# Fourteen row transfers moved from the SyncE queue to the ScalarE queue

### Which function is being tuned?

```python
xn = rms_norm(x, norm_g)
proj = xn @ w_in            # x_lru, z_lru, q, k, v, z_gla, a_lo, gate_logits
# branch A: causal conv -> RG-LRU scan -> times silu(z_lru) -> @ w_lru_o
# branch B: for each chunk
S_new = exp(b_last) * S + einsum('bhsd,bhsv->bhdv', k * exp(b_last - b), v)
o     = att @ v + (q * exp(b)) @ S
# merge: sigmoid(gA) * yA + sigmoid(gB) * yB, @ w_out, + x, rms_norm
```

### Which lines change?

The row transfers are issued by ScalarE, on its own DMA queue. The first two are issued ahead of the square root of block 6, and each later one, `load_rows(j)`, directly behind the copy `rows_hi(j-1)`. Their waits are the same. SyncE keeps the weights: it issues the tiles of v, then one further tile, waits for the last of the key tiles (`kt_lo`), issues the masks and then seven weight tiles with nothing between them.

```diff
@@ SyncE
-            def load_rows(j):
-                half, tt = M_ITEMS[j]
-                if j < ROWS:
-                    sp.wait_ge(s["kT_done"], HEADS)
-                    sp.wait_ge(s["w_ok"], KT - 2)
-                else:
-                    sp.wait_ge(s["row_lo"], j - ROWS + 1)
-                sp.dma_start(rowraw[:, j % ROWS], t["x_rows"][tt][:, half * 512:(half + 1) * 512]).then_inc(s_row[j % ROWS], 16)
...
-            for m in range(N_V, N_V + 6):
+            for m in range(N_V, N_V + VT):
                 load(m)
-            load_rows(0)
-            load_rows(1)
-            load(N_V + 6)
-            load(N_V + 7)
-            for j in range(len(M_ITEMS)):
-                if j >= ROWS:
-                    load_rows(j)
-                if j == PT - 1:
-                    sp.wait_ge(s["kt_lo"], PT)
-                    sp.dma_start(lmask[:, :, :], t["level_masks"]).then_inc(s["mask_in"], 16)
-                if j >= PT - 1:
-                    load(N_V + VT + j - PT + 1)
+            load(N_V + VT)
+            sp.wait_ge(s["kt_lo"], PT)
+            sp.dma_start(lmask[:, :, :], t["level_masks"]).then_inc(s["mask_in"], 16)
+            for m in range(N_V + VT + 1, N_V + VT + PT + 1):
+                load(m)
@@ ScalarE
+            def load_rows(j):
+
+                half, tt = M_ITEMS[j]
+                if j < ROWS:
+                    act.wait_ge(s["kT_done"], HEADS)
+                    act.wait_ge(s["w_ok"], KT - 2)
+                else:
+                    act.wait_ge(s["row_lo"], j - ROWS + 1)
+                act.dma_start(rowraw[:, j % ROWS], t["x_rows"][tt][:, half * 512:(half + 1) * 512]).then_inc(s_row[j % ROWS], 16)
...
+            load_rows(0)
+            load_rows(1)
             input_root(KT - 2)
             keys_hi(0)
             values_out(0)
             rows_hi(0)
             keys_hi(1)
             rows_hi(1)
+            load_rows(2)
             values_out(1)
             keys_hi(2)
             r_tanh(KT - 1)
             i_tanh(KT - 1)
             values_out(2)
             rows_hi(2)
+            load_rows(3)
             keys_hi(3)
             decay(KT - 1)
             rows_hi(3)
+            load_rows(4)
...
             rows_hi(6)
+            load_rows(7)
...
             rows_hi(7)
+            load_rows(8)
             level_exp(0)
             rows_hi(8)
+            load_rows(9)
             rows_hi(9)
+            load_rows(10)
             m_store(0)
             m_store(2)
```

More of the change, by code:

```diff
@@ L1059, in _ @@
             rows_hi(3)
+            load_rows(4)
             keys_hi(4)
             rows_hi(4)
+            load_rows(5)
             input_root(KT - 1)
@@ L1065, in _ @@
             rows_hi(5)
+            load_rows(6)
             keys_hi(6)
             rows_hi(6)
+            load_rows(7)
             def level_exp(l):
@@ L1087, in _ @@
             rows_hi(10)
+            load_rows(11)
             values_turned(2)
@@ L1091, in _ @@
             rows_hi(11)
+            load_rows(12)
             level_exp(4)
             rows_hi(12)
+            load_rows(13)
             level_exp(5)
```

### Where does the old version spend its time?

The page is one execution under the profiler, slowest core; times in us unless marked ns, Lnnn a source line. Parts: engine busy times, 40 slices in busy tenths (PEclk is TensorE's granted clock), DMA queues, the critical chain, the costliest instruction groups (busy, mean ns, idle before and its releaser), DMA issues.

```text
span 424.8 us, 6392 instructions; the slowest of 8 cores (419.6 to 424.8 us)
## 1 busy us (share of the span) xinstructions
PE 391.7 (92%) x2622; PEld 365.2 (86%) x2622; DVE 244.3 (58%) x387; ACT 202.5 (48%) x271; POOL 99.7 (23%) x56
## 2 busy tenths in 40 slices
PE   1787999999999999999999999999569999999994
PEld 1574999999999999999999999988458898589994
DVE  3499526897775767586476857637326530253312
ACT  3782337279651496821987316883343112310031
POOL 0262030060632003602027000585223200000000
PEclk9999999999999999999999999999959999998998
DMA  7996023035233343161432418823864077899001
GB/s 192 325 316 209 3 62 115 35 103 159 99 91 120 100 134 123 33 183 46 95 122 99 149 37 232 209 75 58 206 201 150 0 198 251 241 324 368 14 2 52
DMA packets 21246, 58.75 MB, mean 138 GB/s; under 512 B 2304, under 2 KB 7424, under 8 KB 21216
## 3 DMA queue, kind: packets, MB, share of 16 engines
q1 hardware_dynamic: 21216, 58.33, 46.0%
HBM read 56.69 MB, written 1.64 MB: 137 GB/s over the span
## 4 chain that ended last, share of the span: by engine, by line
PE 56%; DVE 13%; ACT 13%; DMA 8%; issue 5%; POOL 3%; SPq 0%; DVEq 0%; ACTq 0%
PE ps L507 20%; PE ps L481 9%; PE ps L482 8%; PE ps L483 8%; DMA raw<-in_w_tiles 5%; PE ps L750 3%; DMA rowraw<-in_x_rows 3%; DVE xc L1276 2%; POOL wlo L430 2%; DVE ti L1311 2%; PE ps L690 1%; ACT tr L931 1%; ACT asq_early L946 1%; DVE sq L1172 1%; PE ps L560 1%
## 5 line engine op out<-in xcount | busy, mean ns | idle before, releaser
L481 PE MATMUL ps<-xa,whi 128*128 128x344 f32 x288 | 93.9, 326 | 3.9 <-DVE kown L1241 2.1
L482 PE MATMUL ps<-xa,whi 128*128 128x344 f32 x288 | 91.9, 319 | 0.0
L483 PE MATMUL ps<-xa,wlo 128*128 128x344 f32 x288 | 91.9, 319 | 0.0
L507 PE MATMUL ps<-xn,raw 128*128 128x136 f32 x640 | 78.2, 279 | 0.0
L507 PEld LDWEIGHTS ps<-xn,raw 128*128 128x128 f32 x640 | 76.8, 190 | 0.2
L481 PEld LDWEIGHTS ps<-xa,whi 128*128 128x128 f32 x288 | 54.1, 188 | 5.9 <-DVE kown L1241 2.9
L482 PEld LDWEIGHTS ps<-xa,whi 128*128 128x128 f32 x288 | 54.0, 188 | 0.4 <-issue 0.4
L483 PEld LDWEIGHTS ps<-xa,wlo 128*128 128x128 f32 x288 | 54.1, 188 | 0.0
L430 POOL TENSOR_TENSOR wlo<-raw,whi 128x1024 fp32r<-128x1024 f32 x12 | 31.1, 2590 | 69.2 <-ACT whi L836 69.2
L1276 DVE SCALAR_TENSOR_TENSOR xc<-xbuf,vec,xc 128x1024 f32<-128x1024 f32 (+1 forms) x48 | 38.5, 872 | 0.0
L481 PE MATMUL ps<-xa,rowhl 128*128 128x512 f32 x56 | 24.1, 430 | 7.6 <-ACT xf L982 7.6
(11 more groups left out here) (211 smaller groups left out, 714.6 us busy)
## 6 DMA issues: line engine op xcount, KB each, us to landing
raw<-in_w_tiles SPq DMA_DIRECT2D x72, 512.0 KB, 6.7
lraw<-in_w_tiles SPq DMA_DIRECT2D x16, 512.0 KB, 9.2
xraw<-in_x_prefix SPq DMA_DIRECT2D x4, 896.0 KB, 14.9
rowraw<-in_x_rows SPq DMA_DIRECT2D x14, 256.0 KB, 3.9
graw<-in_w_gates SPq DMA_DIRECT2D x8, 128.0 KB, 3.2
xraw<-in_x_own SPq DMA_DIRECT2D x1, 544.0 KB, 5.7
xf<-in_x_own SPq DMA_DIRECT2D x1, 544.0 KB, 7.7
out_y<-xf SPq DMA_DIRECT2D x2, 272.0 KB, 2.6
```

The lines of the kernel that those rows point to most:

```text
L481: pe.matmul(dst, wh, mh, start=first, stop=False)
L482: pe.matmul(dst, wh, ml, start=False, stop=False)
L483: return pe.matmul(dst, wl, mh, start=False, stop=last)
L507: ins = pe.matmul(ps[:, bank, c0:c0 + OWN], w[:, k, :], operand[:, k, :], start=k == 0, stop=k == KT - 1)
```

### How fast was the old version?

| what | value |
|---|---|
| time, median of 3 runs | 437.76 us (427.36 to 437.83) |
| profiled execution, its own time | 426.56 us |
| its span, slowest core | 424.8 us |
| TensorE matmul busy | 391.7 us (92%) |
| VectorE busy | 244.3 us (58%) |
| ScalarE busy | 202.5 us (48%) |
| GpSimd busy | 99.7 us (23%) |
| share of row transfers in the chain that ended last | 3% |
| the 14 row transfers, issue to landing, median | 3.9 us |
| bytes moved | 58.75 MB, mean 138 GB/s |

### What did the forecast say?

TensorE was taken to bound the kernel nearly everywhere, with one hole at item 7. From the quickest run, 427.36 us, a gain of 1.5 weighed against a loss of 2.4 gave about 1 us lost: 428.5 us, range 423 to 438.

### What happened to the run time?

The kernel now needs 1.3% more time.

The kernel got slower. The changed kernel's runs took 434.51 us at the median (432.41 to 436.51, 4 runs) beside 432.56 us for the kernel before (426.67 to 437.83, 4 runs); the ratio is 1.0127, with a 95% interval of 1.0102 to 1.0152, or about 5.4 us.

A forecast was written before the change was run, and what follows sets the result against it.

The forecast's parts named there:

- Where the end is set, and by what: M stage, item 7 of TensorE: starts at 311.30 us because the first half's store stands behind the copy of row 9.
- Three transfers in series replace two, row 7 issued near 295.4 us: Rows 7 to 9: one in flight instead of two, row 7 issued hardly earlier than before.
- The sum: Start of the store before item 7: 295.4 us + 3 row transfers + 3 x 0.64 us, against 310.49 before.
- A contended row takes 5.2 us: Rows 7 to 9 sharing with the weight burst: 5.2 us each, store at 312.9 us, a loss of 2.4 us.
- The sharing: Contended row of 256 KB: gets a third of 199 GB/s beside the weight tiles, so 3.9 us for its bytes.
- the latency as a constant: Contended row: 1.3 us of latency remain, from 2.6 us at least less 1.3 for the bytes.
- About 1 us lost, by weighing a gain of 1.5 against a loss of 2.4: Whole kernel: leaned to the contended case, about 1 us lost; within 2% given 0.83.
- The uncontended case: Rows 7 to 9 at the median of 3.9 us each: store at 309.0 us, a gain of 1.5 us.
- At most 7 us to be had from faster rows: M stage: TensorE busy 7.68 of 15 us, so about 7 us is the most faster rows can give.
- Rows 10 to 13 have slack, and the tiles aren't wanted sooner: After rows 7 to 9: later rows have slack, and weight tiles aren't wanted until the stage is over.

### Why the prediction missed

The main cause of the slowdown is the burst of weight tiles that the change let loose, met by rows that now travel one at a time. SyncE had issued one 512 KB tile behind each row; with the rows gone from its program it issued seven within 5 us, just ahead of rows 8 and 9. These took 10.02 and 6.64 us to land on the slowest core, the store that frees the banks for item 7 began at 315.77 us in place of 310.49, and the time rose by 1.27% (1.02 to 1.52%). With the meter put back alone, rows still on ScalarE's queue, row 8 and row 9 took 5.90 and 2.84 us. The store began at 310.7 and 310.0 us in the median core of two profiles, against 315.6 and 316.0 for the changed kernel and 309.0 for the kernel before. The median span of the dies whose mean clocks were 0.969 or more came back to 422.8 us, against 429.5 for the changed kernel and 422.0 for the kernel before. The timed ratios of that kernel to the kernel before contradict each other (0.984 and 1.014), so this rests on the spans of 3, 4 and 10 dies, on the store and on the row times. With the tiles held back altogether the rows took 2.94 and 3.24 us and the span fell to 417.0 us.

- *Where the end is set, and by what.* Right. It is TensorE's wait at item 7 (the first of the second half of the stage, which needs the banks of the first) for the store behind the copy of row 9; the time moved with it in every run, but for three cores of the kernel with the tiles held back and the rows on ScalarE, whose end a later row set.
- *Three transfers in series replace two, row 7 issued near 295.4 us.* Right in kind: 295.25 us, and rows 8 and 9 issued 0.03 us behind the landing of the row before. The sum put three copies of 0.64 us, 1.9 us, between the transfers and the store. The next row did not wait for the copy to end, and only 0.6 us came on top of the three transfers, which made the forecast 1.3 us too late and hid a part of the error below.
- *A contended row takes 5.2 us: 1.3 us of latency, and 3.9 us in which two bytes of weights pass for each of its own at 199 GB/s.* This is the term that was mis-sized, and the reason for the miss. Three rows took 3.24, 10.02 and 6.64 us, 19.9 in place of 15.6 us. The sharing was right: while the pieces of row 8 moved, 2.2 bytes of weights passed for each of its own (0.48 beside 0.22 MB), at 236 GB/s, and it took 4.6 us from the first piece to the last. The step that failed is the latency as a constant, taken from the quickest row: row 8 waited 4.9 us, row 9 3.6 us and row 7 1.8 us for the first piece to move, 10.3 us together, and landed 0.4 to 0.5 us behind the last, where the sum has 3.9 us for all of it. With nothing else on its way a row waited 1.0 us. The wait went up with the burst (0.9 to 1.1 us with the tiles held back, 1.9 to 4.5 with them metered, 3.6 to 5.0 in the burst, over eight cores each); its cause stays open.
- *About 1 us lost, by weighing a gain of 1.5 against a loss of 2.4.* Wrong: 5.4 us. The uncontended case had no place in the mix, since the burst was certain from the program. On row 7, which was issued ahead of the burst and took 3.24 us, it did hold.
- *At most 7 us to be had from faster rows.* Near in number, but the reckoning left something out. Holding the weight tiles back in the kernel before took 7.3 us off its span, with rows 7 and 9 still 3.37 and 2.87 us in its chain, and the hole went from 7.6 to 0.9 us on the slowest core. The clock comes on top: TensorE came out of the hole at its lower level, with its products of item 7 0.43 us apart in the kernel before, at a granted clock of 0.50 (1.2 GHz), and 0.23 us apart where the rows were never late and the clock stayed at 1.00 (2.4 GHz).
- *Rows 10 to 13 have slack, and the tiles aren't wanted sooner.* Right for the changed kernel: from 321 to 345 us TensorE waited for nothing.

Of the two rival explanations, the series alone costs 1 to 1.4 us with the tiles metered and 2.0 us with them held; in the burst, letting rows 8 and 9 overlap brought the span from about 429 down to 424.9 us, so there it made up half of the loss or somewhat more. The queue of ScalarE was no slower: rows on it landed in 2.9 to 3.3 us once nothing was ahead of them.

### What carries over to other kernels?

A transfer that waits in program order also meters every transfer behind it. Before moving it to another engine, list what is then issued at once. Time a transfer in such a crowd in two parts, the wait for its first piece and the stretch in which its pieces move, and take neither from a lone transfer: here they were 4.9 and 4.6 us in place of 1.0 and 1.3 us. Bytes issued ahead were no measure of the delay, which was 9.5 to 10.6 us where four tiles had been issued ahead and 8.2 to 9.4 us where six or seven had. If a late transfer is on the path, hold back the bulk that nobody needs yet: this took 7.3 us off the kernel before, while the second queue took nothing off.

### What did the runs show of the hardware?

- A queue of its own did not save the small transfer from the crowd: 256 KB issued on ScalarE's queue took 10.02 us behind 2 MB just issued on SyncE's, and 2.9 us with nothing ahead. Of the 10.02 us, 4.9 passed before its first piece moved and 4.6 while it moved, beside the tiles. The Trainium skill, "DMA: Bandwidth & Descriptors", section "Queues, rings and completion order", has each DMA engine take turns between the queues that have work, a packet at a time. For the second part the trace agrees in kind, with 112 pieces of the row beside 128 of the tiles from 304 to 307 us; how long one turn is, it doesn't show. The cause of the first part stays open.
- A hole in TensorE's work costs more than itself. In the changed kernel the hole was 11.4 us, and the granted clock was 0.53 over 6.7 us of it and 0.50 over the 5.8 us behind it, which in this kernel is 0.2 us more for each of 12 products. The kernel before paid the same for its hole of 7.6 us, so this is no part of the difference between the two.
